# Eight expert chunks sent between w_out's pieces, w_mod's row blocks issued by GpSimd, gate2 summed among w_out's products

## The chip, the cores and the metric

The program runs on one core of a Trainium2 chip. The metric is the device time of one execution in microseconds; the figure for a kernel is the median of its runs. All weights lie in HBM and are read once per execution, in float32.

## The reference, cut to what matters

One layer of a decoder trunk on 256 tokens of width 2048:

```
mod  = silu(c) @ w_mod + b_mod            # 6 rows of 2048: shift1 scale1 gate1 shift2 scale2 gate2
h    = rmsnorm(x) * g1 * (1 + scale1) + shift1
proj = h @ w_in                            # four head groups A, B, C, D
y    = concat(norm(A), norm(B), norm(C), norm(D))      # conv, window attention, state space, stick-breaking
x    = x + gate1 * (y @ w_out)
h    = rmsnorm(x) * g2 * (1 + scale2) + shift2
x    = x + gate2 * moe(h)                  # router: 1 of 4 groups, 2 of its 4 experts; 16 experts in all
out  = rmsnorm(x) * final_g
```

`w_mod` is 2048 x 12288. Its first 4096 columns (shift1, scale1) are needed before everything else and are read by columns. The other 8192 are read as 32 row blocks of 128 x 4096, 16 for gate1 and shift2, 16 for scale2 and gate2. `w_out` is 2048 x 2048, and each expert has 24 MiB of weights.

## The kernel before, in words

The kernel is written as one program for each engine, with semaphores between them. SBUF holds six weight slots of 2 MiB (`NSLOT`). The work has three stages.

First stage (to about 163 us): SyncE loads w_mod's columns and part of w_in, VectorE forms the column sums, TensorE the first products.

Second stage, the trunk (about 163 to 547 us): the table `STEPS` gives TensorE and ScalarE their order, `DVE_STEPS` VectorE's. In `STEPS`, ("g", group, half) is a half of an input projection (1.5 or 2 MiB of w_in), ("wo", n, half) a half of 512 output columns of w_out (2 MiB), ("N", n) the sum of squares of a group's norm, ("B1", n) to ("B3", n), ("C0"...) and ("D1"...) are parts of the mixers, ("M", n) sums a row block's accumulator over partitions, ("R", n) is a part of the router. In `DVE_STEPS`, ("mods", n) takes n row blocks of w_mod: `modulate` multiplies a block by a column of cond and adds it to an accumulator, one instruction of 4096 elements for each block. ("X", n) adds the mixed output to x.

Weights of this stage go to slots 0 and 1 in turn, row blocks of w_mod to slots 2 and 3 in turn, and slots 4 and 5 serve as scratch of the mixers. `stream()` writes one list, `ITEMS`, of all transfers of the first two stages, in which `MODS_BEHIND` places the row blocks behind pieces of w_in and w_out. SyncE walks through the list: for each item it waits until the item that was in the slot before is used, and then issues the transfer. So a row block that waits for its slot holds back all pieces behind it.

Third stage (from about 558 us): 16 experts, 12 chunks of 2 MiB each, through eight slots (`eslot`). Chunk m of the whole row waits for the eighth chunk before it (`slot_used`); the first eight wait for what used their place in the trunk. They are issued behind the last item of the list. The place that w_out's last pieces use, and the accumulators of gate1 and gate2, become expert slots too.

Between the second and the third stage lies the routing: logits, softmax, choice of two experts (VectorE, small instructions), a count by TensorE (`r_pos`), one-hot tables (VectorE), and the gather of the first expert's tokens (TensorE). `keep_busy(n)` issues n products whose result nobody reads.

Line numbers of the kernel before: L823 products of ("g"), L858 router, L846 `keep_busy`, L900 ("N"), L979 ("M", 0) and ("M", 3), L989 ("M", 1) and ("M", 2), L1042 products of ("wo"), L1051 `r_pos`, L1066 gather, L1119 gate and up products of an expert, L1276 `modulate`, L1258 every tensor_tensor of VectorE, L411 SyncE's transfers of the trunk, L425 of the experts.

Of the kernel before, what the change touches and what calls it, by code (L numbers as in the profile page):

```python
# [14 lines left out]
ALU = mybir.AluOpType  # L15
# [3 lines left out]
D = 2048  # L19
SEQ = 256  # L20
P = 128
# [53 lines left out]
MODS_BEHIND = {("g", 3, 0): 2, ("g", 3, 1): 3, ("g", 4, 0): 1, ("g", 4, 1): 2, ("g", 5, 0): 1, ("g", 5, 1): 2,  # L75
               ("g", 7, 0): 2, ("g", 7, 1): 2, ("g", 8, 0): 1, ("g", 8, 1): 3, ("g", 9, 0): 2, ("g", 9, 1): 2,
               ("wo", 0, 0): 2, ("wo", 1, 0): 2, ("wo", 0, 1): 2, ("wo", 1, 1): 3}
# [23 lines left out]
def stream():  # L101

    items = []
    for g in range(KT // 2):
        items += [("cols", g, 0), ("cols", g, 1), ("first", g)]
    left = [("mod", r, k) for r in (1, 2) for k in range(KT)]
    for s in STEPS:  # L110
        if s[0] in ("g", "wo"):
            items.append(s)
            for _ in range(MODS_BEHIND.get(s, 0)):
                items.append(left.pop(0))
    assert not left
    return items


def trunk(nc, x, c, w_mod, b_mod, norm1_g, norm2_g, w_in, w_out, conv_a_w, gn_a, attn_sinks, gn_b,
# [3 lines left out]
    with ctx:  # L123
# [87 lines left out]
        pgT = [at(HID + 1792 + 512 * u, 4, P) for u in range(2)]  # L211
# [4 lines left out]
        gate1_b = at(ACC_B, D)  # L216
        gate2_h = at(H1 + 3072, 1024)
        EORDER = (4, 5, 2, 3, 0, 1)
        eslot = [i * SLOT for i in EORDER] + [ACC_B, ACC_A]
# [50 lines left out]
        eslot_full = [slot_full[i] for i in EORDER] + [ev("eslot_full"), ev("eslot_full_a")]  # L270
# [23 lines left out]
        def transfers(last, slot):  # L294

            return sum(2 if n < NFIRST else 1 for n in range(last + 1) if slot_of[n] == slot)
# [6 lines left out]
        TRUNK_FILLS = [transfers(NITEMS - 1, s) for s in EORDER] + [0, 0]  # L303
# [8 lines left out]
        def arrived(eng, it):  # L312
            n = where[it]
            eng.wait_ge(slot_full[slot_of[n]], 16 * transfers(n, slot_of[n]))
            return at(slot_of[n] * SLOT, SLOT)
# [48 lines left out]
        def _(sp):  # L364
# [10 lines left out]
            for n, it in enumerate(ITEMS):  # L375
# [5 lines left out]
                if it[0] == "mod":  # L381
                    _, r, k = it
                    src = w_mod[0, k * P:(k + 1) * P, r * 4096:(r + 1) * 4096]
                elif it[0] == "cols":
# [27 lines left out]

            def expert_chunk(m, start):

                j, s = m % 12, m % ESLOT
                if j < 8:

                    w, first, width, adj = (moe_w_gate, moe_w_up)[j % 2], (j // 2) * 512 * FF, FF, ADJ
                else:

                    w, first, width, adj = moe_w_down, (j - 8) * 2 * P * D, D, 1
                run = adj * width
                src = bass.AP(w.tensor, start + first, [[run, P], [P * run, SLOT // run], [1, run]])
                dst = at(eslot[s], SLOT).rearrange("p (k n) -> p k n", n=run)
                sp.dma_start(dst, src).then_inc(eslot_full[s], 16)  # L425


            for m in range(12 * NE):
                if m == 0:
# [1339 lines left out]
```

## Time and profile before

| | us |
|---|---|
| median of 3 runs (1539.91 to 1540.75) | 1539.92 |
| the profiled execution's own time | 1539.68 |
| its span, first to last instruction | 1537.7 |
| around the span (1539.68 - 1537.7) | 1.98 |

TensorE is busy for 94% of the span, VectorE 37%, ScalarE 11%, GpSimd 1%; the mean granted TensorE clock is 0.98 of full speed. The DMA engines move 573.71 MB, 373 GB/s over the span. TensorE's records come in pairs: each float32 product of the program is two of them, and their ends are modelled, so that a group's time includes some 0.15 us in which the next one has begun.

### The profile page before, as it was taken

The numbers are of one execution on the slowest core, as the hardware profiler recorded it, in microseconds if no ns is written. First come the engines' busy times: TensorE is split into PE (matmuls) and PEld (weight loads), VectorE is DVE, ScalarE is ACT, GpSimd is POOL, SyncE is SP. The second block draws the span as 40 slices with busy tenths as digits, with TensorE's granted clock in tenths as the row PEclk, the third lists the DMA queues.
The fourth block names the chain that finished last, engine by engine and source line by source line (L and its number), as shares of the span: only waits on it lengthen the run. The fifth ranks groups of instructions, "written<-read, shape, count | busy, mean of one in ns | idle before, by whom it ended". The sixth has DMA issues, their size and how long they took to land.

```text
span 1537.7 us, 16215 instructions
## 1 busy us (share of the span) xinstructions
PE 1441.9 (94%) x7112; PEld 755.1 (49%) x7112; DVE 564.9 (37%) x754; ACT 175.3 (11%) x317; POOL 14.2 (1%) x22
## 2 busy tenths in 40 slices
PE   4989999989997999999999999899999999999994
PEld 3767878878643555344434334244343443442431
DVE  4776678775863133222221211221212122211113
ACT  3000342111100112001001001011010110100102
POOL 2000000000000000000000000000000000000000
PEclk9999999999998999999999999999999999999998
DMA  9999979886796779999999999999999999999992
GB/s 341 369 364 351 386 293 382 317 348 233 307 362 219 300 291 398 421 420 420 420 421 420 420 421 420 421 419 420 420 411 409 404 421 420 420 421 384 404 416 91
DMA packets 120742, 573.71 MB, mean 373 GB/s; under 512 B 6686, under 2 KB 43690, under 8 KB 66730
## 3 DMA queue, kind: packets, MB, share of 16 engines
q1 hardware_dynamic: 118168, 566.39, 92.0%
q10 hardware_dynamic: 2452, 5.43, 1.0%
q8 instruction: 108, 1.77, 0.5%
q14 instruction: 14, 0.11, 0.0%
HBM read 569.71 MB, written 2.10 MB: 372 GB/s over the span
## 4 chain that ended last, share of the span: by engine, by line
PE 75%; DMA 16%; DVE 5%; SPq 2%; issue 1%; ACT 0%; ACTq 0%; DVEq 0%
PE ps L1119 21%; PE ps L1150 15%; PE ps L823 11%; DMA mem<-in_moe_w_up 11%; PE ps L1066 8%; PE ps L1042 6%; DMA mem<-in_w_mod 4%; PE ps L1087 3%; DVE mem L1310 2%; PE ps L1128 2%; PE ps L787 1%; SPq L389 1%; DVE mem L1276 1%; PE ps L1154 1%; DVE mem L1258 1%
## 5 line engine op out<-in xcount | busy, mean ns | idle before, releaser
L1119 PE MATMUL ps<-mem 128*64 128x512 f32 x2048 | 456.9, 596 | 21.3 <-DMA mem<-in_moe_w_up 18.0
L1119 PEld LDWEIGHTS ps<-mem 128*64 128x64 f32 x2048 | 141.0, 137 | 318.5 <-issue 318.3
L1258 DVE TENSOR_TENSOR mem<-mem,ps 128x1024 f32<-128x1024 f32 (+1 forms) x100 | 100.9, 1038 | 355.3 <-PE ps L1087 186.7
L1150 PE MATMUL ps<-mem 128*64 128x512 f32 x1024 | 226.4, 595 | 0.8 <-ACT mem L711 0.8
L823 PE MATMUL ps<-mem 128*128 128x256 f32 x864 | 189.9, 381 | 1.1 <-ACT mem L549 1.1
L1258 DVE TENSOR_TENSOR mem<-ps,mem 128x512 f32<-128x512 f32 (+4 forms) x88 | 57.1, 681 | 360.1 <-PE ps L1150 208.6
L823 PEld LDWEIGHTS ps<-mem 128*128 128x128 f32 x864 | 163.8, 191 | 24.9 <-ACT mem L549 1.5
L1276 DVE SCALAR_TENSOR_TENSOR mem<-mem 128x4096 f32<-128x4096 f32 x32 | 143.4, 4482 | 31.4 <-DMA mem<-in_w_mod 30.4
L1150 PEld LDWEIGHTS ps<-mem 128*64 128x64 f32 x1024 | 70.9, 137 | 143.2 <-issue 141.8
L1066 PEld LDWEIGHTS ps<-mem 128*128 128x128 f32 x1024 | 123.1, 196 | 15.8 <-issue 13.8
L1066 PE MATMUL ps<-mem 128*128 128x96 f32 x1024 | 128.6, 284 | 0.1
L1042 PE MATMUL ps<-mem 128*128 128x512 f32 x256 | 114.4, 606 | 11.1 <-DMA mem<-in_w_out 11.1
L708 ACT ACTIVATE mem<-ps 128x512 f32<-128x512 f32 x16 | 9.6, 597 | 742.9 <-PE ps L1119 627.0
L1310 DVE SCALAR_TENSOR_TENSOR mem<-mem 128x512 f32<-128x512 f32 x120 | 90.2, 752 | 4.7 <-DVE mem L1310 0.4
L1042 PEld LDWEIGHTS ps<-mem 128*128 128x128 f32 x256 | 49.2, 195 | 71.8 <-issue 71.1
L1087 PE MATMUL ps<-mem 64*128 64x512 f32 x256 | 63.3, 615 | 0.8 <-DVE mem L1258 0.8
L1258 DVE TENSOR_TENSOR mem<-mem 128x512 f32<-128x512 f32 (+10 forms) x108 | 60.8, 585 | 7.2 <-ACT mem L598 3.1
L787 PE MATMUL ps<-mem 128*128 128x256 f32 x256 | 63.0, 397 | 0.0
L787 PEld LDWEIGHTS ps<-mem 128*128 128x128 f32 x256 | 50.0, 198 | 13.7 <-issue 7.6
L692 ACT ACTIVATE mem<-ps,mem 128x96 f32<-128x96 f32 x128 | 43.1, 441 | 51.1 <-PE ps L1066 51.1
L1609 DVE COPY mem<-ps 128x512 f32<-128x512 f32 x16 | 11.1, 692 | 99.2 <-PE ps L1076 99.2
L1087 PEld LDWEIGHTS ps<-mem 64*128 64x128 f32 x256 | 22.1, 186 | 41.7 <-issue 39.7
(256 smaller groups left out, 645.7 us busy)
## 6 DMA issues: line engine op xcount, KB each, us to landing
mem<-in_moe_w_gate SPq DMA_DIRECT2D x64, 2048.0 KB, 23.6
mem<-in_moe_w_up SPq DMA_DIRECT2D x64, 2048.0 KB, 25.8
mem<-in_moe_w_down SPq DMA_DIRECT2D x64, 2048.0 KB, 26.3
mem<-in_w_mod SPq DMA_DIRECT2D x32, 2048.0 KB, 9.4
mem<-in_w_mod SPq DMA_DIRECT2D x32, 1024.0 KB, 12.8
mem<-in_w_in SPq DMA_DIRECT2D x12, 2048.0 KB, 13.4
mem<-in_w_out SPq DMA_DIRECT2D x8, 2048.0 KB, 11.0
mem<-in_w_in SPq DMA_DIRECT2D x8, 1544.0 KB, 10.2
```

The costliest lines, as they stand in the source:

```text
L692: ins = nc.scalar.activation(xg[e % 2][:, kt, :], src[:, kk, 0:CAP], ACT.Identity, scale=a2[:, kt:kt + 1], bias=sh2[:, kt:kt + 1])
L787: ins = mm(ps[:, m * SEQ:(m + 1) * SEQ], wq[:, m * P:(m + 1) * P], h1T[:, k, :], start=(k == 0 and m % 2 == 0), stop=(k == KT - 1 and m % ...
L823: ins = mm(two[:, m * SEQ:(m + 1) * SEQ], w[:, kk, m * P:(m + 1) * P], h1T[:, k, :], start=(k == 0 and m % 2 == 0), stop=(k == KT - 1 and ...
L1042: ins = mm(bank(2 * (n % 2) + t), yT[:, kt, t * P:(t + 1) * P], w[:, kk, :], start=(half == 0 and kk == 0), stop=(half == 1 and kk == 7))
L1066: ins = mm(o, x1[:, t, feature(kt)], pos1h[:, t, :], start=(t == 0), stop=(t == NT - 1))
L1087: ins = mm(bank(b + 2 * h + t), pgT[e % 2][rows, t, :], y_sb[rows, 512 * p:512 * p + 512], start=True, stop=not full)
L1119: ins = mm(bank(own(e) + m)[XH * hf:XH * hf + XH, :], xg[e % 2][:, kt, 0:XH], ws[m][:, kk, hf * 512:(hf + 1) * 512], start=(kt == 0), stop ...
L1128: ins = mm(bank(own(e) + 2)[XT * c4:XT * c4 + XT, :], xg[e % 2][:, kt, XH:CAP], ws[c4 // 2][:, kk, (c4 % 2) * 512:(c4 % 2 + 1) * 512], sta ...
L1150: ins = mm(bank(own(e) + 1 + q)[XH * h:XH * h + XH, :], hidT[:, f, 0:XH], w[:, f % 2, c0:c0 + 512], start=(f == 0), stop=(f == 7))
L1258: return V.tensor_tensor(o, a, b, op)
L1276: V.scalar_tensor_tensor(acc[r], w, cond[:, k:k + 1], acc[r], ALU.mult, ALU.add).then_inc(mod_used, 1)
L1310: ins = V.scalar_tensor_tensor(a, w[:, r, :], cond[:, k:k + 1], a, ALU.mult, ALU.add)
```

## The change

The list `ITEMS` no longer has the row blocks among the pieces: they stand at its end, SyncE walks only up to them, and GpSimd issues all 32 in order, each when its slot (2 or 3) is free, with two semaphores of their own (`mod_full`). SyncE's list in turn takes the first eight expert chunks in, behind w_out's pieces, as `CHUNKS_BEHIND` says; the eight expert slots stand in another order, so that the first chunks take the places that come free first. The third ("M", 3), which summed gate2 after the logits in four banks, goes; ("G", 0) and ("G", 1) sum its halves through bank 6, among w_out's products, and ScalarE copies each out. `keep_busy(2)` ahead of `r_pos` becomes `keep_busy(8)`. In `DVE_STEPS`, the squares of group C become a step of their own, ("NS", 2), and stand behind one row block instead of three; two more row blocks stand ahead of ("B1", 1), one fewer behind ("X", 0).

```diff
 STEPS
-    ("wo", 1, 1), ("MT", 1), ("wo", 2, 0), ("M", 2), ("R", 0), ("MT", 2), ("wo", 2, 1), ("R", 1), ("wo", 3, 0), ("R", 2),
-    ("wo", 3, 1), ("R", 3), ("M", 3),
+    ("wo", 1, 1), ("MT", 1), ("wo", 2, 0), ("M", 2), ("G", 0), ("R", 0), ("MT", 2), ("wo", 2, 1), ("G", 1), ("R", 1),
+    ("wo", 3, 0), ("R", 2), ("wo", 3, 1), ("R", 3),
 ]
...
-MODS_BEHIND = {("g", 3, 0): 2, ("g", 3, 1): 3, ("g", 4, 0): 1, ("g", 4, 1): 2, ("g", 5, 0): 1, ("g", 5, 1): 2,
...
+CHUNKS_BEHIND = {("wo", 1, 1): (0,), ("wo", 2, 0): (1,), ("wo", 2, 1): (2,), ("wo", 3, 0): (3, 4),
+                 ("wo", 3, 1): (5, 6, 7)}
...
+    items += [s for s in STEPS if s[0] in ("g", "wo")]
+    return items + [("mod", r, k) for r in (1, 2) for k in range(KT)]
...
-        EORDER = (4, 5, 2, 3, 0, 1)
-        eslot = [i * SLOT for i in EORDER] + [ACC_B, ACC_A]
+        eslot = [4 * SLOT, 5 * SLOT, ACC_B, 2 * SLOT, 3 * SLOT, ACC_A, 0, SLOT]
...
+            def first_chunk(m):
+
+                if m < 2:
+                    sp.wait_ge(ev("N_scaled"), 4)
+                elif m == 2:
+                    sp.wait_ge(ev("M_summed1"), 1)
+                elif m == 5:
+                    sp.wait_ge(ev("M_summed3"), 2)
+                else:
+                    slot = {3: 2, 4: 3, 6: 0, 7: 1}[m]
+                    sp.wait_ge(*used(ITEMS[last_in(slot, NITEMS)]))
+                expert_chunk(m, expert_at(0) * EXPERT)
...
+            pool.wait_ge(slot_full[slot_of[NFIRST - 1]], 16 * transfers(NFIRST - 1, slot_of[NFIRST - 1]))
+            for it in mods:
+                _, r, k = it
+                slot = slot_of[where[it]]
+                pool.wait_ge(*used(ITEMS[last_in(slot, where[it])]))
+                nc.gpsimd.dma_start(at(slot * SLOT, SLOT), w_mod[0, k * P:(k + 1) * P, r * 4096:(r + 1) * 4096])\
+                  .then_inc(mod_full[mod_no[it] % 2], 16)
...
+                elif k == "G":
+
+                    pe.wait_ge(mod_used, 32)
+                    pe.wait_ge(ev("M_out0"), 1)
+                    if n == 1:
+                        pe.wait_ge(ev("M_out3"), 1)
+                    for h in range(2):
+                        ins = mm(bank(6)[XH * h:XH * h + XH, :], ones[:, 0:XH],
+                                 acc[2][:, D + 1024 * h + 512 * n:D + 1024 * h + 512 * n + 512], start=True, stop=True)
+                    ins.then_inc(ev("M_summed3"), 1)
...
                     if n in (1, 2):
+                        pe.wait_ge(ev("M_out3"), 2)
                         router(n - 1)
...
-            keep_busy(2)
+            keep_busy(8)
             pe.wait_ge(ev("r_sel"), 1)
```

SyncE's transfers from w_out's second piece to the first chunks of the experts; `128x4096` is a row block of w_mod, `128x8x512` a piece of w_out, `128x2x2048` an expert chunk. Before:

```order
L411 DMA mem<-in_w_out 128x8x512
L411 DMA mem<-in_w_mod 128x4096 x2
L411 DMA mem<-in_w_out 128x8x512
L411 DMA mem<-in_w_mod 128x4096 x2
L411 DMA mem<-in_w_out 128x8x512
L411 DMA mem<-in_w_mod 128x4096 x3
L411 DMA mem<-in_w_out 128x8x512 x4
L425 DMA mem<-in_moe_w_gate 128x2x2048
L425 DMA mem<-in_moe_w_up 128x2x2048
```

The same queue in the changed kernel, from w_out's first four pieces on:

```order
L432 DMA mem<-in_w_out 128x8x512 x4
L384 DMA mem<-in_moe_w_gate 128x2x2048
L432 DMA mem<-in_w_out 128x8x512
L384 DMA mem<-in_moe_w_up 128x2x2048
L432 DMA mem<-in_w_out 128x8x512
L384 DMA mem<-in_moe_w_gate 128x2x2048
L432 DMA mem<-in_w_out 128x8x512
L384 DMA mem<-in_moe_w_up 128x2x2048
L384 DMA mem<-in_moe_w_gate 128x2x2048
L432 DMA mem<-in_w_out 128x8x512
L384 DMA mem<-in_moe_w_up 128x2x2048
```

The row blocks have left this queue, and one or two expert chunks stand behind each of w_out's last five pieces.

VectorE from the second half of the state-space mixer (`C_mixed`) to the scaling of its norm (`N_root`), with the semaphores waited for; `128x4096` is `modulate`. Before:

```order
L1436 SCALAR_TENSOR_TENSOR mem<-mem,ps 128x128 x3
L1276 SCALAR_TENSOR_TENSOR mem<-mem 128x4096 [waits bias_in2,slot_full2]
L1276 SCALAR_TENSOR_TENSOR mem<-mem 128x4096 [waits mod_used,slot_full3]
L1276 SCALAR_TENSOR_TENSOR mem<-mem 128x4096 [waits mod_used,slot_full2]
L1258 TENSOR_TENSOR mem<-mem 128x1024 [waits group_out,C_y]
L1258 TENSOR_TENSOR mem<-mem 128x1024 [waits dve_link]
L1479 RECIPROCAL mem<-mem 128x256 [waits N_root]
```

The same place in the changed kernel:

```order
L1453 SCALAR_TENSOR_TENSOR mem<-mem,ps 128x128 x3
L1289 SCALAR_TENSOR_TENSOR mem<-mem 128x4096 [waits bias_in2,mod_full0]
L1271 TENSOR_TENSOR mem<-mem 128x1024 [waits group_out,C_y]
L1271 TENSOR_TENSOR mem<-mem 128x1024 [waits dve_link]
L1289 SCALAR_TENSOR_TENSOR mem<-mem 128x4096 [waits mod_used,mod_full1]
L1491 RECIPROCAL mem<-mem 128x256 [waits N_root]
```

The two products that give the squares of group C (`128x1024`) stand behind one row block instead of three, and one row block has moved behind them; the third is taken later.

TensorE from the last part of the router (the `128x16` products) to the count of the choices (the last row, `r_pos`). Before:

```order
L1012 MATMUL ps<-mem 128x128 x8
L846 MATMUL ps<-mem 128x512
L858 MATMUL ps<-mem 128x16 x8
L979 MATMUL ps<-mem 128x512 x4
L846 MATMUL ps<-mem 128x512 x2
L1051 MATMUL ps<-mem 128x16
```

The same place in the changed kernel:

```order
L1025 MATMUL ps<-mem 128x128 x8
L853 MATMUL ps<-mem 128x512
L865 MATMUL ps<-mem 128x16 x8
L853 MATMUL ps<-mem 128x512 x8
L1065 MATMUL ps<-mem 128x16
```

Where four sums of gate2 and two unread products stood, eight unread products stand now. The sums have gone to two places behind ("wo", 2, 0) and ("wo", 2, 1), as two products of `64x512` at each.

## Rows read from the trace of the kernel before

**Rows 1.** The page's first line.

```profile
span 1537.7 us, 16215 instructions
```

**Rows 2.** Waits of TensorE: who waited for whom, us in total, times, longest.

```profile
PE ps L1119 <- DMA mem<-in_moe_w_up: 18.0, 16, 2.0
...
PE ps L1042 <- DMA mem<-in_w_out: 11.1, 2, 8.9
...
PE ps L900 <- DVE mem L1258: 7.0, 1, 7.0
```

**Rows 3.** TensorE's timeline: start, us, what, records, [idle before, releaser].

```profile
254.38 1.89 PE L900 MATMUL ps<-mem 128*128 128x256 f32 x8
...
329.99 3.78 PE L900 MATMUL ps<-mem 128*128 128x256 f32 x8 [7.01 <-DVE mem L1258]
333.56 14.24 PE L823 MATMUL ps<-mem 128*128 128x256 f32 x64
```

**Rows 4.** VectorE's timeline from 310 to 330 us.

```profile
310.05 9.07 DVE L1276 SCALAR_TENSOR_TENSOR mem<-mem 128x4096 f32<-128x4096 f32 x2
323.05 4.49 DVE L1276 SCALAR_TENSOR_TENSOR mem<-mem 128x4096 f32<-128x4096 f32 x1 [3.94 <-DMA mem<-in_w_mod]
327.45 2.48 DVE L1258 TENSOR_TENSOR mem<-mem 128x1024 f32<-128x1024 f32 x2
```

**Rows 5.** TensorE's timeline from 451 to 492 us.

```profile
451.54 13.97 PE L1042 MATMUL ps<-mem 128*128 128x512 f32 x32 [2.24 <-DMA mem<-in_w_out]
465.34 0.99 PE L996 MATMUL ps<-mem 128*128 128x4 f32 x8
475.22 16.77 PE L1042 MATMUL ps<-mem 128*128 128x512 f32 x32 [8.88 <-DMA mem<-in_w_out]
```

**Rows 6.** SyncE's issues in order of time: the last row blocks.

```profile
443.26 19.22 SPq L411 DMA_DIRECT2D mem<-in_w_mod  x3
```

**Rows 7.** The page's groups: busy us, mean ns of one; idle before, its releaser.

```profile
L1119 PE MATMUL ps<-mem 128*64 128x512 f32 x2048 | 456.9, 596 | 21.3 <-DMA mem<-in_moe_w_up 18.0
...
L1276 DVE SCALAR_TENSOR_TENSOR mem<-mem 128x4096 f32<-128x4096 f32 x32 | 143.4, 4482 | 31.4 <-DMA mem<-in_w_mod 30.4
```

**Rows 8.** TensorE's timeline from 548 to 562 us.

```profile
548.35 5.37 PE L979 MATMUL ps<-mem 128*128 128x512 f32 x8 [0.63 <-DVE mem L1530]
553.56 1.88 PE L846 MATMUL ps<-mem 128*128 128x512 f32 x4
555.27 0.29 PE L1051 MATMUL ps<-mem 128*128 128x16 f32 x2
...
558.36 4.01 PE L1066 MATMUL ps<-mem 128*128 128x96 f32 x32
```

**Rows 9.** VectorE's timeline: the last choice, whose second instruction is `r_sel`.

```profile
554.24 0.64 DVE L1258 TENSOR_TENSOR mem<-mem 128x32 f32<-128x32 f32 x3
```

**Rows 10.** A stretch of 2 us: stretch, length, PE, PEld, DVE, ACT, POOL, clock, DMA, GB/s.

```profile
550.00:552.00 2.00, 2.00 (x4) 0.68 (x2) 1.70 (x12) 0.00 (x0) 0.00 (x0) 0.50 1.00 426
```

**Rows 11.** SyncE's issues: the ninth to twelfth expert chunk.

```profile
566.00 12.87 SPq L425 DMA_DIRECT2D mem<-in_moe_w_down  x4
```

**Rows 12.** VectorE's timeline at ("B1", 1): its first and its last instructions.

```profile
382.34 0.42 DVE L1447 SCALAR_TENSOR_TENSOR mem<-mem,ps 128x256 f32<-128x256 f32 x1 [11.89 <-PE ps L953]
...
392.61 1.83 DVE L1258 TENSOR_TENSOR mem<-mem 128x512 f32<-128x512 f32 x2
```

**Rows 13.** TensorE's timeline: ("g", 7, 0), and the first transpose of ("B2", 1).

```profile
256.48 14.06 PE L823 MATMUL ps<-mem 128*128 128x256 f32 x64
...
396.15 0.27 PE L962 MATMUL ps<-mem 128*128 128x128 f32 x1
```

**Rows 14.** The page's DMA issues: transfers, KB each, median us to landing.

```profile
mem<-in_w_mod SPq DMA_DIRECT2D x32, 2048.0 KB, 9.4
```

**Rows 15.** w_mod's transfers by line: ns to issue, first and last start.

```profile
L411 SPq DMA_DIRECT2D mem<-in_w_mod x32: 327/328/581, 149.7 to 462.2; - x32
```

**Rows 16.** SyncE's issues: the piece for ("g", 7, 0).

```profile
242.52 0.38 SPq L411 DMA_DIRECT2D mem<-in_w_in  x1
```

More of the change, by code:

```diff
@@ L210, in trunk @@
         hidT = at(HID + 1024, 8, CAP)
-        pgT = [at(HID + 1792 + 512 * u, 4, P) for u in range(2)]
+        pgT = [at(H1 + 3072 + 512 * u, 4, P) for u in range(2)]
         assert HID + 2816 <= XG + 5888
@@ L294, in transfers @@
         def transfers(last, slot):
-            return sum(2 if n < NFIRST else 1 for n in range(last + 1) if slot_of[n] == slot)
+            return sum(2 if n < NFIRST else 1 for n in range(last + 1) if slot_of[n] == slot and ITEMS[n][0] != "mod")
         def expert_fills(m):
             return m // ESLOT + 1
-        TRUNK_FILLS = [transfers(NITEMS - 1, s) for s in EORDER] + [0, 0]
+        TRUNK_FILLS = [0 if s is None else transfers(NITEMS - 1, s) for s in (4, 5, None, 2, 3, None, 0, 1)]
         MAIN_FILLS = [TRUNK_FILLS[s] + len(range(s, 12 * NE, ESLOT)) for s in range(ESLOT)]
@@ L411, in _ @@
                 sp.dma_start(dst, src).then_inc(slot_full[slot], 16)
[L413 to L429, printed above, removed]
-                    sp.wait_ge(ev("N_scaled"), 4)
-                elif 2 <= m < 6:
-                    sp.wait_ge(*used(ITEMS[last_in(EORDER[m], NITEMS)]))
-                elif m == 6:
-                    sp.wait_ge(ev("x1_ready"), 4)
-                elif m == 7:
-                    sp.wait_ge(ev("M_summed3"), 1)
-                elif m >= ESLOT:
-                    sp.wait_ge(main["slot_used"], m - ESLOT + 1)
+                for m in CHUNKS_BEHIND.get(it, ()):
+                    first_chunk(m)
+            for m in range(ESLOT, 12 * NE):
+                sp.wait_ge(main["slot_used"], m - ESLOT + 1)
                 expert_chunk(m, expert_at(m // 12) * EXPERT)
@@ L642, in _ @@
                     nc.scalar.activation(gate1_b, bank(4, 4), ACT.Copy).then_inc(ev("M_out0"), 1)
+                elif k == "G":
+                    act.wait_ge(ev("M_summed3"), n + 1)
+                    nc.scalar.activation(gate2_h[:, 512 * n:512 * n + 512], bank(6), ACT.Copy).then_inc(ev("M_out3"), 1)
                 elif k == "M" and n in (1, 2):
@@ L673, in _ @@
             nc.scalar.activation(probs, probs, ACT.Exp).then_inc(ev("r_exp"), 1)
-            act.wait_ge(ev("M_summed3"), 1)
-            for h in range(2):
-                rows = slice(XH * h, XH * h + XH)
-                ins = nc.scalar.activation(gate2_h[rows, :], bank(4 + 2 * h, 2)[rows, :], ACT.Copy)
-            ins.then_inc(ev("M_out3"), 1)
             def take_gathered(L, e):
@@ L968, in _ @@
                     values(t_a, t_b, vB, lambda j, a: n, "B_mixed")
[L969 to L980 removed]
+                elif s == ("M", 0):
+                    pe.wait_ge(mod_used, 16)
+                    pe.wait_ge(ev("N_root"), NORM_NO[1])
+                    pe.wait_ge(ev("B_out"), 2)
+                    for q in range(4):
+                        ins = mm(bank(4 + q), ones, acc[1][:, q * 512:(q + 1) * 512], start=True, stop=True)
+                    ins.then_inc(ev("M_summed0"), 1)
+                elif k == "G":
+                    pe.wait_ge(mod_used, 32)
[6 more added lines that the diff above has]
+                    ins.then_inc(ev("M_summed3"), 1)
                 elif k == "M":
```

66 lines of the change are left out of this document (28 added, 38 removed), and 6 rows, old and new, of the table DVE_STEPS.

## The prediction, made before the changed kernel ran

> **What bounds the kernel now.** I first read how the span of 1537.7 us [rows 1] is filled: TensorE is busy for 94% of it, so a change can gain only where TensorE waits, where its clock is low, or where work leaves its path. So the list of TensorE's waits came next [rows 2]. The largest entry is the third stage's: 18.0 us in 16 waits for the experts' up weights. The two below it are the trunk's: 11.1 us for pieces of w_out and 7.0 us for VectorE. Then I went to the timelines at these two places.
>
> The 7.0 us stand at 323 us. TensorE wants to sum the squares of group C ("N", 2), and they come late: it is idle for 7.01 us, and the sum then takes 3.78 us [rows 3], where the same sum at 254 us took 1.89 us. VectorE shows why [rows 4]: behind the last step of the mixer it takes three row blocks, 310.05 to 327.5 us, the third of them after a wait of 3.94 us for its transfer, and only then the two products that TensorE waits for (2.48 us).
>
> The 11.1 us are two waits for w_out, 2.24 and 8.88 us [rows 5]. SyncE's issues name the cause [rows 6]: from 443.26 to 462.48 us SyncE hands out three row blocks, one at a time as their slots come free. The piece of w_out for 475 us stands behind them in the same list. Its slot had been free since the products of ("wo", 0, 1) ended, before TensorE began at 451.54 us. After that wait 32 records take 16.77 us instead of 13.97 us.
>
> So in the trunk the list of transfers, not the bandwidth, makes TensorE wait.
>
> **The change part by part.**
>
> *Squares of group C.* In the changed order VectorE takes one row block (4.48 us [rows 7]), 310.05 to 314.5 us, then the squares, 317.0 us. TensorE needs them at 322.98 us (329.99 less 7.01). The wait goes with 6 us to spare, and so does the low clock behind it: 7.01 + (3.78 - 1.89) = 8.90 us. It needs the next piece of w_in some 9 us earlier too; SyncE can issue that as soon as its slot is free, when the piece before the last is used. If VectorE were more than 6 us late, the gain would shrink one for one. **-8.9**, between -9.0 and -7.
>
> *w_out's pieces.* No row block stands ahead of them. The piece that was issued at 462.5 us can go out before 451.5 us in the old time, behind one expert chunk at most, and is needed at 466.3 us (465.34 + 0.99, [rows 5]). Both waits and the slow products go: 2.24 + 8.88 + (16.77 - 13.97) = 13.92 us. The cover is at least 14.8 us from the slot's release to need, while the transfer took 12.7 us there (462.5 to 475.2 us, [rows 5, 6]). **-13.9**; if each of the two pieces were still some 2 us late, -10.
>
> *Expert chunks.* Each waits for an event that TensorE or VectorE has passed by then (the norms, the sum of shift2, the last row blocks, gate2's sums), and each w_out piece has at least the 13.97 us of another piece's products, with two chunks ahead of it at most (some 5 us each at the 426 GB/s of [rows 10]). Chunks 3 and 4 could hold back w_out's last piece, since they wait for the last row blocks. VectorE takes the last of these, 4.48 us, behind ("wo", 1, 1), and is done long before the 13.97 us of ("wo", 2, 0) end, whose slot the piece ahead needs anyway. So this costs nothing. It gains nothing either: the ninth chunk was issued at 566.00 us [rows 11], when the first expert released its first slot, and that release, not the first eight chunks, starts the flow on which the later waits for experts hang. The 18.0 us of [rows 2] stay, and the third stage moves as a whole with its first product.
>
> *gate2's sums.* Two groups of four records with 64 columns of output now stand on TensorE's path. By the experts' products of that shape, 456.9 us for 2048 records [rows 7], eight cost 1.78 us. Nothing hides them: TensorE's next products follow directly. That ScalarE must empty bank 6 between them is covered by w_out's products (13.97 us). **+1.8**, between 1 and 3.
>
> *The end of the trunk.* Before, eight records of gate2's sums began at 548.35 us, after a wait of 0.63 us, and four filler records brought TensorE to 555.27 us, where it counts the choices [rows 8]: 12 records in 6.92 us, part of them at the low clock (0.50 in 550 to 552 us, [rows 10]), the level of 1.2 GHz. Now 16 filler records begin at 547.72 us. With the same slow stretch they take 6.92 us and 1.71 us (553.56 to 555.27 us) for four more, and end at 556.35 us: 1.08 us later than before. VectorE's choice is ready at about 554.7 us [rows 9], so the filler, not VectorE, sets the count. The rest to the first gather at 558.36 us is a chain behind the count and moves with it. Without any slow stretch it would be 16 x 0.43 = 6.8 us, 554.8 us with `r_sel`, a gain of 0.5 us; with a slow stretch half as long again, +2. **+1.1**.
>
> *Four row blocks ahead of ("B1", 1)*, where two stood. VectorE waited there for 11.89 us [rows 12]. It ends its softmax at 394.44 us, 1.7 us before TensorE transposes the result at 396.15 us [rows 13]. Two slots mean that the third block's load starts when the first block is done. With the median landing of 9.4 us [rows 14] it ends 13.9 us after the first one, and the fourth, whose load started 4.48 us later, 18.4 us after it. The second block ended 4.48 us after the first, and with the wait the softmax began 16.4 us after it. So it begins 2.0 us late, against 1.7 us of slack. With landings of 12 us it is 2.9 us. **+0.5**, between 0 and 3.
>
> *Row blocks issued by GpSimd.* No row of this trace shows a transfer issued by GpSimd. The nearest is SyncE's own, 9.4 us to landing. A quicker landing gains nothing beyond the terms above; I take the same landing, since waits in one's own queue fall away and the transfers of two queues now share the engines.
>
> The sum: -8.90 - 13.92 + 1.78 + 1.08 + 0.5 = -19.5 us. Against the profiled execution's own 1539.68 us this is 1520.2 us; against the median of the runs, 0.24 us higher, 1520.5 us. I say **1520**.
>
> **The rivals.**
>
> *GpSimd's transfers land late (slower).* The 32 row blocks went out from 149.7 to 462.2 us [rows 15], one per 9.77 us. With two slots, a block can be taken every (landing + 4.48) / 2, so the landing that just holds the old pace is 2 x 9.77 - 4.48 = 15.1 us. At that landing the row blocks end as late as before, and the gain is gone with +1.8 and +1.1 left, 1542.6 us; at 16 us the 32 blocks take 15.2 us longer still, 1558 us. For it: the median of 9.4 us leaves less than 6 us. Against it: 15 us is 1.6 times the median, and VectorE waits for row blocks for only 30.4 us in all [rows 7] while they share a queue. A milder form, 12 us, costs 3 us at ("B1", 1) and some 3 us elsewhere: 1526 us. The Trainium skill speaks for this rival (SBUF — State Buffer, SBUF: two separate sides): descriptors of a transfer issued by GpSimd cannot be written while VectorE holds the port that the two share, so the transfer seems blocked by a VectorE copy. No row here shows it. What it would do in this kernel is worked out from rows: a load is released at the end of one row block and VectorE's next is often another, 4.48 us; held for that long, a landing is 13.9 us, still below 15.1.
>
> *Pieces of w_in are squeezed by row blocks.* When both queues have work, a piece may have to wait for the two row blocks in flight. The tightest piece was issued at 242.52 us [rows 16] and needed at 256.48 us [rows 13], 13.96 us; two row blocks ahead of it at 5 us each (2.1 MB at the 426 GB/s of [rows 10]) beside a landing of 7 us make 17 us, 3 us late. Three pieces of this kind cost 9 us and two spells of low clock of 2 us each: 1533 us. Against it: only one row block, and late in that stretch, falls into the tight ones. The Trainium skill (DMA: Bandwidth & Descriptors, Queues, rings and completion order) has the engines take turns between queues by packets; a row block's rows of 16 KB beside 2 KB of w_in would then favour the row block.
>
> *The change does not remove the waits.* w_out's pieces come late again, behind chunks that share the queue, so that only the squares' 8.9 us are gained: with +3.4 about 1534 us. Against it stand the 14.8 us of cover.
>
> **How the numbers follow.** The forecast, all waits gone and small new ones, has a chance of 0.68, with a range of its own of 1515 to 1525. Mild lateness of row blocks (1526) and squeezed pieces (1533) have 0.16 together, w_out's pieces late again 0.05, GpSimd far too late 0.08; 0.03 is left for no change. The range reaches to 1534 at the upper end, past the squeezed pieces, and to 1514 at the lower (the end of the trunk at -0.5 instead of +1.1, no wait at ("B1", 1), sums of gate2 at 1 us, and an estimate of 3 us for waits in the trunk that an earlier row block shortens). Outside lie some 2 in 10. Faster by more than 0.2% (3 us, about what a measurement of this kernel can tell): 0.89; within 0.2%: 0.03; slower: 0.08.
>
> **What would show it.** In the profile after, TensorE should have no wait for VectorE's products at ("N", 2) and none for w_out; the first of the experts' products should begin near 542.9 us (562.4, where the gather of [rows 8] ends, less 19.5); the stretch from there to the end should last as long as before (975.3 us), with the same waits for up weights. The count of the choices should begin after the filler and not after VectorE. GpSimd's issues should stand where VectorE's row blocks end, with landings below 12 us. I would be wrong if VectorE's idle time before row blocks grew beyond 30 us, if TensorE waited for w_in, or if w_out's pieces were issued later than their slots are released.

## The result and the profile after

The changed kernel takes **1531.26 us** (median of 7 runs, 1527.55 to 1534.08) against 1540.1 us for the kernel before in the same measurement: a ratio of 0.9936, 95% interval 0.9925 to 0.9947. It is faster, by 8.8 us. The forecast was 1520 us, a gain of 19.5 us. The sign is right and the time lies in the stated range of 1514 to 1534 us, but 10.7 us of the gain did not come, and the forecast's own range (1515 to 1525 us) was missed.

The page's first line after answers to [rows 1]; the profiled execution's own time is 1530.0 us.

```profile
span 1527.5 us, 16243 instructions
```

TensorE's waits after, as in [rows 2]:

```profile
PE ps L1133 <- DMA mem<-in_moe_w_up: 16.3, 14, 1.5
...
PE ps L1056 <- DMA mem<-in_w_out: 4.5, 2, 2.8
...
PE ps L893 <- DVE mem L1271: 2.4, 1, 2.4
...
PE ps L969 <- DVE mem L1271: 1.1, 1, 1.1
```

The wait of 7.0 us at the sums of group C is gone, and of the 11.1 us for w_out 4.5 us are left. The row of 2.4 us is new: the second state-space step, ("D2", 0). To see where time was won and lost, take the same instruction in both timelines and subtract the starts. TensorE's timeline after (start, us, what, records, [idle before, releaser]):

```profile
163.44 14.08 PE L830 MATMUL ps<-mem 128*128 128x256 f32 x64 [1.11 <-ACT mem L557]
...
195.49 1.12 PE L893 MATMUL ps<-mem 128*128 128x512 f32 x2 [2.44 <-DVE mem L1271]
...
197.00 1.92 PE L893 MATMUL ps<-mem 128*128 128x512 f32 x2
...
200.72 13.98 PE L830 MATMUL ps<-mem 128*128 128x256 f32 x64
...
328.42 13.98 PE L830 MATMUL ps<-mem 128*128 128x256 f32 x64
...
426.76 3.67 PE L982 MATMUL ps<-mem 128*128 128x512 f32 x8 [0.61 <-issue]
433.21 13.97 PE L1056 MATMUL ps<-mem 128*128 128x512 f32 x32 [2.78 <-DMA mem<-in_w_out]
...
464.63 13.97 PE L1056 MATMUL ps<-mem 128*128 128x512 f32 x32 [1.70 <-DMA mem<-in_w_out]
478.53 1.07 PE L1002 MATMUL ps<-mem 128*32 128x512 f32 x8
...
534.64 1.93 PE L865 MATMUL ps<-mem 128*128 128x16 f32 x16
536.42 7.11 PE L853 MATMUL ps<-mem 128*128 128x512 f32 x16
543.56 0.40 PE L1065 MATMUL ps<-mem 128*128 128x16 f32 x2
...
546.75 4.01 PE L1080 MATMUL ps<-mem 128*128 128x96 f32 x32
```

The counterparts in the kernel before that [rows 3, 8] don't already hold:

```profile
163.77 14.08 PE L823 MATMUL ps<-mem 128*128 128x256 f32 x64 [1.11 <-ACT mem L549]
...
193.21 1.02 PE L886 MATMUL ps<-mem 128*128 128x512 f32 x2
...
196.65 13.98 PE L823 MATMUL ps<-mem 128*128 128x256 f32 x64
...
430.85 3.67 PE L979 MATMUL ps<-mem 128*128 128x512 f32 x8 [0.61 <-issue]
...
491.92 1.07 PE L989 MATMUL ps<-mem 128*32 128x512 f32 x8
...
545.79 1.93 PE L858 MATMUL ps<-mem 128*128 128x16 f32 x16
```

| place | before | after | shift | change since the row above | forecast |
|---|---|---|---|---|---|
| ("g", 3, 0) | 163.77 | 163.44 | -0.3 | | |
| ("g", 4, 0), behind ("D2", 0) | 196.65 | 200.72 | +4.1 | **+4.4** | none |
| ("g", 9, 0), behind ("N", 2) | 333.56 | 328.42 | -5.1 | -9.2 | -8.9 |
| ("M", 0), behind ("B1", 1) | 430.85 | 426.76 | -4.1 | +1.1 | +0.5 |
| ("M", 2), behind ("wo", 2, 0) | 491.92 | 478.53 | -13.4 | **-9.3** | -13.9 |
| last router products, behind gate2's sums | 545.79 | 534.64 | -11.2 | +2.2 | +1.8 |
| count of the choices | 555.27 | 543.56 | -11.7 | -0.6 | +1.1 |
| first gather | 558.36 | 546.75 | -11.6 | +0.1 | 0 |
| end of the span | 1537.7 | 1527.5 | -10.2 | +1.4 | 0 |

Two entries carry nearly the whole difference: a loss at ("D2", 0) that the prediction did not have, and w_out. VectorE's timeline after shows the first: the first and the fifth of the five row blocks ahead of the step, and the step itself.

```profile
160.89 4.48 DVE L1289 SCALAR_TENSOR_TENSOR mem<-mem 128x4096 f32<-128x4096 f32 x1 [12.15 <-DMA mem<-in_w_mod]
...
187.95 4.49 DVE L1289 SCALAR_TENSOR_TENSOR mem<-mem 128x4096 f32<-128x4096 f32 x1 [2.26 <-DMA mem<-in_w_mod]
192.35 1.75 DVE L1372 SCALAR_TENSOR_TENSOR mem<-mem 128x1536 f32<-128x1536 f32 x1
194.14 1.29 DVE L1271 TENSOR_TENSOR mem<-mem 128x512 f32<-128x512 f32 x2
```

The same four in the kernel before:

```profile
157.09 4.48 DVE L1276 SCALAR_TENSOR_TENSOR mem<-mem 128x4096 f32<-128x4096 f32 x1 [8.02 <-DMA mem<-in_w_mod]
...
185.41 4.48 DVE L1276 SCALAR_TENSOR_TENSOR mem<-mem 128x4096 f32<-128x4096 f32 x1 [2.27 <-DMA mem<-in_w_mod]
189.82 1.75 DVE L1355 SCALAR_TENSOR_TENSOR mem<-mem 128x1536 f32<-128x1536 f32 x1
191.60 1.29 DVE L1258 TENSOR_TENSOR mem<-mem 128x512 f32<-128x512 f32 x2
```

Before, VectorE was done at 192.89 us and TensorE began at 193.21 us: 0.3 us of slack. After, the fifth row block lands 2.5 us later, so TensorE waits 2.44 us, and the step then runs slowly: 5.2 us from 195.49 to 200.72 us, where it was 3.4 us (193.21 to 196.65 us).

For w_out, the piece that TensorE wants at 430.4 us (("wo", 0, 1)) was issued at 407.3 us and took 25.8 us to land; the longest before was 18.5 us. What the queues moved from 405 to 415 us, which holds the first 7.7 us of its way (queue: packets, MB, share of the 16 engines), GpSimd's queue first, SyncE's second:

```profile
q0 software_dynamic: 188, 2.82, 71.4%
...
q1 hardware_dynamic: 346, 0.71, 18.2%
```

These sums hide how the two share: 286 of SyncE's 346 packets went out from 412 to 414 us, when GpSimd's queue moved only 29, between two row blocks. Where both have work, as from 416 to 418 us, they move as many packets, one for one, and GpSimd's (0.79 MB in 48) are eight times as large:

```profile
q0 software_dynamic: 48, 0.79, 92.4%
...
q1 hardware_dynamic: 48, 0.10, 12.6%
```

A third transfer travels there too: the load of the layer's input x, 2 MiB, that ScalarE's queue issues at 414.7 us. From 420 to 424 us it took 80.2% of the engines with 163 packets of 8 KB, beside 162 packets of SyncE's queue, 21.9%.

GpSimd's issues, the answer to [rows 14, 15]: ns to issue, first and last start; then us to landing, least, median, most; then VectorE's group, as in [rows 7].

```profile
L506 POOL DMA_DIRECT2D mem<-in_w_mod x32: 530/530/677, 150.0 to 453.3; - x32
...
DMA to landing us min/median/max: 7.5/10.2/15.7
```

```profile
L1289 DVE SCALAR_TENSOR_TENSOR mem<-mem 128x4096 f32<-128x4096 f32 x32 | 143.4, 4482 | 33.0 <-DMA mem<-in_w_mod 32.1
```

### The profile page after: what moved, and what is told of

It is laid out like the page before. It is cut to its first block, busy times and chain, and to the rows that moved or that the text cites. A ratio compares the mean times of both kernels' runs of the same rounds, so it can differ in the third digit from the quotient of the medians.

```text
span 1527.5 us, 16243 instructions
## 1 busy us (share of the span) xinstructions
PE 1442.7 (94%) x7124; PEld 752.4 (49%) x7124; DVE 565.0 (37%) x754; ACT 174.5 (11%) x317; POOL 31.3 (2%) x54
## 4 chain that ended last, share of the span: by engine, by line
PE 71%; DMA 19%; DVE 7%; issue 1%; ACT 1%; SPq 1%; ACTq 0%; DVEq 0%; POOLq 0%
PE ps L1133 21%; PE ps L1164 15%; DMA mem<-in_moe_w_up 11%; PE ps L1080 8%; PE ps L830 8%; DMA mem<-in_w_mod 5%; PE ps L1056 5%; DVE mem L1323 3%; DMA mem<-in_w_out 3%; PE ps L1101 3%; PE ps L1142 2%; DVE mem L1289 1%; DVE mem L1271 1%; PE ps L1168 1%; PE ps L794 1%
## 5 line engine op out<-in xcount | busy, mean ns | idle before, releaser
L1133 PE MATMUL ps<-mem 128*64 128x512 f32 x2048 | 456.7, 596 | 21.1 <-DMA mem<-in_moe_w_up 16.3
L1289 DVE SCALAR_TENSOR_TENSOR mem<-mem 128x4096 f32<-128x4096 f32 x32 | 143.4, 4482 | 33.0 <-DMA mem<-in_w_mod 32.1
L1621 DVE COPY mem<-ps 128x512 f32<-128x512 f32 x16 | 11.1, 692 | 99.9 <-PE ps L1090 99.9
## 6 DMA issues: line engine op xcount, KB each, us to landing
mem<-in_moe_w_gate SPq DMA_DIRECT2D x64, 2048.0 KB, 23.1
mem<-in_w_mod POOLq DMA_DIRECT2D x32, 2048.0 KB, 10.2
mem<-in_w_out SPq DMA_DIRECT2D x8, 2048.0 KB, 13.4
```

The lines of the kernel that those rows point to most:

```text
L1133: ins = mm(bank(own(e) + m)[XH * hf:XH * hf + XH, :], xg[e % 2][:, kt, 0:XH], ws[m][:, kk, hf * 512:(hf + 1) * 512], start=(kt == 0), stop ...
L1289: V.scalar_tensor_tensor(acc[r], w, cond[:, k:k + 1], acc[r], ALU.mult, ALU.add).then_inc(mod_used, 1)
```

## The experiments

All are timed against the kernel before, on one chip for each set: 1541.5 us for the first four kernels, 1540.6 us for the next four, 1541.1 and 1541.4 us for the rest. In the profiles ("g", 3, 0) starts anywhere between 163.4 and 166.2 us, in kernels that are alike up to there, and the stretch from the first gather to the end takes 979.2 to 981.6 us; so an effect of 1 or 2 us is read from the step in which it arises, and the total is only its check.

### Is it the piece of w_in that makes the first row blocks late?

```diff
+                    if it == ("g", 3, 1):
+                        sp.wait_ge(mod_full[1], 16)
```

> The changed kernel, but SyncE holds the second half of the first projection piece of this stage, ("g", 3, 1), back until the second row block of w_mod has landed. Theory of order: the first row blocks land 4 us later than before because that piece of w_in now goes out ahead of them. Then the first two blocks land at about 157 and 162 us instead of 160.9 and 166.3, the wait of 2.44 us ahead of ("D2", 0) and the low clock behind it (1.8 us) go, and the first gather begins at about 542.5 us instead of 546.75: 4 us faster than the changed kernel. Rival, the issuer: transfers issued by GpSimd are slower to land by themselves; then the landings and the wait stay as they are, within 1 us.

1534.62 us (10 runs), ratio 0.9960 (0.9943 to 0.9978). With ("g", 3, 1) held until the second row block has landed, the first two row blocks are there at 158.26 and 163.12 us, 2.6 and 3.2 us earlier than in the change: so they were late because they shared the engines with that piece. But now the piece is late, some 19 us from issue to landing, and the fifth row block comes at 192.4 us. TensorE's timeline: the two waits together cost more than the one they replace.

```profile
182.40 15.77 PE L832 MATMUL ps<-mem 128*128 128x256 f32 x64 [2.80 <-DMA mem<-in_w_in]
...
199.94 1.13 PE L895 MATMUL ps<-mem 128*128 128x512 f32 x2 [1.77 <-DVE mem L1273]
```

### One row block fewer ahead of the first state-space step

```diff
-    ("mods", 5), ("D1", 0), ("mods", 1), ("D2", 0), ...
+    ("mods", 4), ("D1", 0), ("mods", 2), ("D2", 0), ...
```

> The changed kernel, but VectorE takes four row blocks ahead of ("D1", 0) instead of five, and two behind it instead of one. Both theories on the late row blocks expect the wait of 2.44 us ahead of ("D2", 0) to go, as the fourth block was done at 185.7 us and the tensor engine wants the result at 193 us. If nothing later takes the gain back, the first gather begins 4.2 us earlier, at about 542.5 us. Rival: the row block that is moved is late at the next step, or the w_out waits (4.5 us in the changed kernel) grow by what is gained, as the transfers there are limited by the bandwidth; then the gather moves by under 2 us.

1526.62 us (4 runs), ratio 0.9901 (0.9878 to 0.9923). ("D2", 0) starts at 192.93 us without a wait, and the first gather at 543.71 us, 3.0 us before the change's. Of the 4.4 us a new wait takes 1.36 us back, for a piece of w_in that took 20 us to land beside the row blocks:

```profile
197.90 14.05 PE L830 MATMUL ps<-mem 128*128 128x256 f32 x64 [1.36 <-DMA mem<-in_w_in]
```

The loss at ("D2", 0) is thus the order of VectorE's steps: the fifth row block, not the step's own work, is what was late.

### Row blocks in smaller packets

Each row block is sent as two transfers of 1 MiB with runs of 2 KB, to see whether the share of GpSimd's queue hangs on the size of its packets.

```diff
+                for b in range(2):
+                    nc.gpsimd.dma_start(... .rearrange("p (a b n) -> p a b n", b=2, n=512)[:, :, b, :], ...)
```

> The changed kernel, but each row block is two transfers of 1 MiB with contiguous runs of 2 KB, as w_out's pieces have, instead of one with rows of 16 KB. Theory of turns: the DMA engines take turns between queues by packets, so that a queue with packets of 16 KB starves one with 2 KB. Then w_out's piece that took 25.8 us to land takes under 18 us, the two waits for w_out (4.5 us) shrink below 1 us, and row blocks land later than now (median 10.2 us), by 1 to 4 us where a piece of w_in is in flight, so that VectorE waits more for them. Rival, the bandwidth: the engines are busy from 410 to 475 us, and the piece is late because too much is in flight, whatever the packets; then its landing and the waits stay within 1 us.

1545.55 us (10 runs), ratio 1.0021 (1.0004 to 1.0038). Two issues for a row block take 1.5 us of GpSimd instead of 0.53 us, and the row blocks come so late that VectorE holds TensorE up for 5.58 us at ("D2", 0), which shifts everything behind it. The total therefore says nothing of the share, but the queues do. The row blocks' packets did not become as small as the pieces': they hold 3.9 KB on average where they held 15, and the pieces' hold 2.0 KB. From 425 to 428 us, while ("wo", 0, 1) travels, the two queues again move nearly the same number of packets, and their shares go with the packets' size:

```profile
q0 software_dynamic: 186, 0.76, 66.6%
q1 hardware_dynamic: 195, 0.40, 36.9%
```

The piece still took 24.3 us. From 433 to 438 us the load of x, the row blocks and the piece moved 144, 144 and 146 packets, and the load of x, with the largest packets of the three (8 KB), took 58.9% of the engines. At ("wo", 0, 1) the wait falls from 2.78 to 1.29 us, but it comes back at ("wo", 2, 0):

```profile
477.98 16.47 PE L1059 MATMUL ps<-mem 128*128 128x512 f32 x32 [5.83 <-DMA mem<-in_w_out]
```

### All expert chunks behind w_out's last piece

```diff
-CHUNKS_BEHIND = {("wo", 1, 1): (0,), ("wo", 2, 0): (1,), ("wo", 2, 1): (2,), ("wo", 3, 0): (3, 4),
-                 ("wo", 3, 1): (5, 6, 7)}
+CHUNKS_BEHIND = {("wo", 3, 1): (0, 1, 2, 3, 4, 5, 6, 7)}
```

> The changed kernel, but the first eight expert chunks stand behind the last piece of w_out, as in the kernel before. Theory that they gain nothing by standing early: the ninth chunk waits for the first slot that the first expert releases, so the third stage runs as now, with no new wait at the first expert; and the wait of 1.70 us for w_out behind the first chunk goes: 0 to 2 us faster. Rival: the early chunks are what fills the engines, and the first expert now waits for its gate and up weights by 5 us or more.

1532.39 us (4 runs), ratio 0.9937 (0.9913 to 0.9962): the change's own time. The early chunks gain nothing, as forecast, but they are not free: without them the wait of 1.70 us at ("wo", 2, 0) is gone, and only the one at ("wo", 0, 1) is left, 2.67 us. The total does not show it; in this profile the step ("D2", 0) waited for 3.72 us instead of 2.44 us.

### Two filler products instead of eight

```diff
-            keep_busy(8)
+            keep_busy(2)
```

> The change with two filler products, as before, instead of eight at the end of the trunk. Theory (the filler keeps TensorE at full clock until the router's choice is there): the first gather starts 0.5 to 1.6 us later than in the change (1.6 is the difference between the +1.1 forecast and the -0.5 read), a window before the gather shows a granted clock near 0.50, total 1531.5 to 1533. Rival (the choice comes at the same time and the gather's products are too few for the clock to matter): gather at 546.5 to 547, total 1531 as the change.

1534.99 us (4 runs), ratio 0.9953 (0.9936 to 0.9970). From the start of the filler to the count of the choices it is 7.14 us here and in the change (541.55 to 548.69 us, 536.42 to 543.56 us), so the eight fillers end just when VectorE has chosen. What they give is the clock behind: from the count to the gather it is 5.67 us here (548.69 to 554.36 us) and 3.19 us in the change, 2.5 us for the filler. The timeline, and the stretch from 550 to 554 us with its granted clock (0.50, the level of 1.2 GHz; in the change it is 1.00 from 543 to 547 us), after 5.2 us in which TensorE did nothing:

```profile
548.69 0.61 PE L1065 MATMUL ps<-mem 128*128 128x16 f32 x2 [5.17 <-DVE mem L1271]
```

```profile
550.00:554.00 4.00, 4.00 (x9) 2.33 (x10) 2.40 (x14) 0.00 (x0) 0.00 (x0) 0.50 0.00 0
```

The median is 3.7 us above the change's, more than the filler explains. This kernel is the change's up to the filler, and its profile shows the start of the trunk going another way: ("D2", 0) does not wait, but the piece of w_in for ("g", 4, 0) takes 23.1 us to land, TensorE waits 4.26 us for it, and its products then take 17.05 us instead of 13.98 us. Measured as in the table above, the loss at the start is 4.4 us up to ("g", 4, 0) in both profiles, and 3.1 us more behind it in this one.

### Row blocks on SyncE's list again, all else as changed

```diff
+                for _ in range(MODS_BEHIND.get(it, 0)):
+                    md = left.pop(0)
...
+                    sp.wait_ge(*used(ITEMS[last_in(s2, where[md])]))
+                    sp.dma_start(at(s2 * SLOT, SLOT), ...).then_inc(mod_full[mod_no[md] % 2], 16)
```

> The change with its 32 row blocks issued by SP again, behind the same pieces as before. Theory (SP's queue held up behind a row block that waits for VectorE was what made w_out's pieces late, and GpSimd's queue then took the transfer engines from the pieces that it overlaps): no piece of w_out takes more than about 18 us to land, against 25.8, but the pieces are issued late again and TensorE waits some 9 to 13 us for them, against 4.5; gather at 550 to 556; total 1535 to 1540. Rival (the transfer engines are simply full, whoever issues): the piece that took 25.8 us still takes over 22, the waits stay near 4.5, total within 1 us of the change's.

1571.81 us (4 runs), ratio 1.0199 (1.0182 to 1.0216): 40 us slower than the change, much more than either theory said. The longest landing of a piece of w_out falls to 19.0 us, near the 18 us of the first theory. But the price of the old queue was far too low in both: SyncE stands still for 26.13 and 25.35 us (its issues, below) with pieces of w_in behind it, and TensorE waits at ("g", 9, 0), ("g", 10, 0) and ("B2", 1). With VectorE's steps in this order the change does not pay without GpSimd's queue.

```profile
288.67 26.13 SPq L444 DMA_DIRECT2D mem<-in_w_mod  x3
...
338.26 25.35 SPq L444 DMA_DIRECT2D mem<-in_w_mod  x2
```

```profile
PE ps L835 <- DMA mem<-in_w_in: 18.3, 2, 14.1
PE ps L974 <- DVE mem L1276: 13.3, 1, 13.3
```

### The squares of group C alone, on the kernel before

```diff
-    ("C2", 0), ("C1", 1), ("mods", 1), ("C2", 1), ("mods", 3), ("N", 2), ...
+    ("C2", 0), ("C1", 1), ("mods", 1), ("C2", 1), ("mods", 1), ("NS", 2), ("mods", 2), ("N", 2), ...
```

> The kernel before with one part of the change alone: the squares of group C one row block after the C steps, two row blocks ahead of the norm's scaling (order of row blocks and transfers otherwise as before). Theory (the two waits on VectorE at the sums and at the group behind them are a whole 8.9 us on the path): first sums of group C without a wait, the next group of w_in at 325 to 326 instead of 333.6; total 1531 to 1534. Rival (what is won is waited for again at w_out's pieces, which SP issues late): TensorE's waits for w_out grow from 11.1 to 16 us or more, total 1536 to 1540.

1537.93 us (10 runs), ratio 0.9983 (0.9973 to 0.9993): 2.7 us, not 8.9. Neither theory had the place: the gain is given back at the very next piece, ("g", 9, 0), not at w_out, whose waits are 9.2 us. SyncE issued that piece only at 315.9 us, behind three row blocks that took it 26.13 us. TensorE's timeline: the sum without a wait, and 3.77 us of wait and 3.0 us of slow products behind it.

```profile
323.80 1.89 PE L900 MATMUL ps<-mem 128*128 128x256 f32 x8
...
329.46 17.00 PE L823 MATMUL ps<-mem 128*128 128x256 f32 x64 [3.77 <-DMA mem<-in_w_in]
```

### One row block held back, with and without the other two edits

GpSimd's 28th row block waits until ("wo", 0, 1) has landed:

```diff
+                if mod_no[it] == 27:
+                    n2 = where[("wo", 0, 1)]
+                    pool.wait_ge(slot_full[slot_of[n2]], 16 * transfers(n2, slot_of[n2]))
```

First together with the four row blocks and the late chunks of two experiments above:

> Four row blocks ahead of the first D step on VectorE, all eight expert chunks behind the last piece of w_out, and GpSimd holds back one row block (the 28th) until the piece (wo,0,1) has landed. Theory (GpSimd's row blocks slow the piece down): that piece lands in 12 to 18 us instead of 25, its wait of 2.5 us goes to under 0.5, the 1.9 us at (wo,2,0) goes with the chunks; the first gather starts at 539 to 541 against 543.7, total 1522 to 1524. Rival (the bytes of that stretch are what counts): the wait reappears at (wo,1,1) or at the row sums, w_out's waits stay at 2.5 to 4.5, total 1525 to 1527.

**1521.72 us** (4 runs), ratio 0.9874 (0.9857 to 0.9890): faster than both kernels. The first gather starts at 540.22 us, ("wo", 0, 1) lands in 10.9 us, no piece of w_out takes more than 19.3 us, and one wait for w_out is left:

```profile
PE ps L1058 <- DMA mem<-in_w_out: 0.7, 1, 0.7
```

In the 10 us from 405 us, in which the piece travels, the shares of the two queues (SyncE's first) have turned about against the change's:

```profile
q1 hardware_dynamic: 1037, 2.09, 55.2%
q0 software_dynamic: 120, 1.70, 41.0%
```

Then the same without the hold:

> The version with four row blocks ahead of the first D step and all eight expert chunks behind w_out's last piece, without the hold. Theory (the row block that overlaps the piece (wo,0,1) takes the transfer engines from it): the piece lands in 22 to 26 us, TensorE waits 2.3 to 2.8 us for it and nothing at (wo,2,0); the gather starts 1.5 to 2.5 us later than in the version with the hold (540.2), total 1523.5 to 1525. Rival (with the chunks gone the stretch has room, and the hold was worth nothing): no wait over 1 us for w_out, gather at 540 to 540.7, total 1521.5 to 1523.

1526.51 us (4 runs), ratio 0.9901 (0.9880 to 0.9922). The piece takes 25.7 us again, and TensorE waits 2.74 us and runs its products in 15.67 us instead of 13.94 us. The total is even 1.5 us above what the theory said. Of the 4.5 us between the gathers here and with the hold, 0.9 us arose before ("g", 3, 0); the hold is worth the other 3.6.

```profile
431.32 15.67 PE L1055 MATMUL ps<-mem 128*128 128x512 f32 x32 [2.74 <-DMA mem<-in_w_out]
```

And the hold alone on the change:

> The change with the hold alone: GpSimd holds back the 28th row block until the piece (wo,0,1) has landed; VectorE's order and the expert chunks as in the change. Theory (that row block on GpSimd's queue is what slowed the piece): it lands in 12 to 18 us instead of 25.8, its wait of 2.8 us is gone, the wait at (wo,2,0) stays near 1.7 and the one at the second D step near 2.4; the gather starts 2 to 3 us earlier at a like start of the first stage, total 1528 to 1529.5. Rival (the held row block is missed later): a wait for VectorE at the row sums or a longer one at (wo,2,0) takes the gain back, total 1530.5 to 1532.

1533.43 us (4 runs), ratio 0.9954 (0.9938 to 0.9970). The rival holds, at a total still above its own: the wait at ("wo", 0, 1) is gone, and the one at ("wo", 2, 0) grows from 1.70 to 4.56 us. That piece goes out 2.1 us earlier now, while GpSimd's next row blocks go out within 1 us of the old times, and it takes 20.2 us to land instead of 17.3 us. That it meets more of them and of the two expert chunks is the likely reason, and no run shows it by itself. Some of the total is not the hold's: ("D2", 0) waited for 3.18 us in this profile instead of 2.44 us.

```profile
465.36 16.29 PE L1059 MATMUL ps<-mem 128*128 128x512 f32 x32 [4.56 <-DMA mem<-in_w_out]
```

### Three row blocks ahead of ("B1", 1) in the fastest version

```diff
-    ("B1", 0), ("mods", 4), ("B1", 1), ("A", 0), ("mods", 2), ("N", 0), ...
+    ("B1", 0), ("mods", 3), ("B1", 1), ("A", 0), ("mods", 3), ("N", 0), ...
```

> The version with four row blocks ahead of the first D step, the chunks last and one row block held, and now three row blocks instead of four ahead of (B1,1), the fourth behind it. Theory (the fourth row block is what TensorE waits for at (B2,1)): that wait of 1.04 us goes, the first gather starts 0.8 to 1.2 us earlier, total 1520.5 to 1521. Rival (the norm of group 0 comes 2 to 4 us later and the next norm's squares with it): a wait for VectorE at the sums of group 1 or at (wo,0,1), total 1521.5 to 1524.

1531.05 us (5 runs), ratio 0.9931 (0.9917 to 0.9946): the wait of 1.04 us at ("B2", 1) goes as expected, but the first gather comes 5.6 us later (545.78 us) and the median is 9 us higher (the profiled executions are 6.9 us apart). The rival's sign is right, its place and size are not: the row block that is put off is loaded in the stretch of w_out instead, beside ("wo", 0, 1), and TensorE waits for the two pieces behind that one.

```profile
442.75 13.97 PE L1058 MATMUL ps<-mem 128*128 128x512 f32 x32 [1.40 <-DMA mem<-in_w_out]
...
461.56 16.08 PE L1058 MATMUL ps<-mem 128*128 128x512 f32 x32 [4.00 <-DMA mem<-in_w_out]
```

## Why the prediction was wrong, step by step

**The step that failed** is the price of nothing for the new places of the transfers: "Row blocks issued by GpSimd ... I take the same landing", and with it "no row block stands ahead of them" at w_out and "this costs nothing" for the chunks. The median landing (10.2 us) was indeed near the old 9.4 us. What the step did not price is what a row block does to a piece that travels at the same time. The list of before kept the two apart, at the price of SyncE's standstill; two queues let them meet, and then GpSimd's takes most (2.82 MB against 0.71 MB from 405 to 415 us): while both have work the packets go one for one, and its own are eight times as large. That the row block is the cause is shown by holding one back: the share turns about, and with the chunks out of the way the waits for w_out fall to 0.7 us. What the load of x adds behind 415 us was not varied in any run.

*Squares of group C*: -9.2 measured, -8.9 forecast; right. But the reason given, that SyncE can issue the next piece as soon as its slot is free, holds only with the row blocks off SyncE's list: alone on the kernel before the edit gave 2.7 us. The sum counted it as a term of its own, and it was not one.

*w_out's pieces*: mis-sized, -9.3 for -13.9. The long wait of [rows 5] went, as forecast: SyncE's standstill was its cause. The two that took its place are 2.78 and 1.70 us: row blocks meet ("wo", 0, 1), and an expert chunk meets ("wo", 2, 0). The cover of 14.8 us was there: ("wo", 2, 0) was issued at 447.2 us and needed at 462.9 us. But it had been held against a landing of 12.7 us, and beside the other queue and the chunks the piece took 17.3 us.

*The missing term*, +4.4 at ("D2", 0): the same cause at the first row blocks, which meet ("g", 3, 1). The rows of VectorE with 0.3 us of slack stood in the trace before; I looked for slack at ("B1", 1), where row blocks were added, and not where they only changed queue. Row blocks beside them make pieces of w_in late as well: the longest landing of one is 29.9 us, where it was 16.8 us before. The piece for ("g", 4, 0) takes 22.3 us, which in the change lies hidden behind the wait at ("D2", 0); where that wait is absent, TensorE waits for this piece, for 1.36 us with one row block fewer ahead and for 4.26 us in the run with two fillers.

*Expert chunks*: no gain, right; no cost, wrong by 1.7 us. *gate2's sums*: +2.2 for +1.8, in its bounds. *("B1", 1)*: +1.1 for +0.5, in its bounds; its own working, 2.0 us late against 1.7 us of slack, gives only 0.3. *End of the trunk*: -0.6, the bound named for "without any slow stretch" (the granted clock is 1.00 from 536 to 543 us); taking the six added fillers out costs 2.5 us, all of it clock. *Third stage*: +1.4 us, within the spread of 2.4 us seen over these profiles. The waits for up weights stay (16.3 us).

*Rivals.* "Pieces of w_in are squeezed by row blocks" (1533 us) had the mechanism and nearly the time; it had been given a share of 0.16 with another. It named w_in alone, and in the change's profile the victims that cost time were ("D2", 0) and pieces of w_out; TensorE's wait for w_in, which the prediction named as a sign of being wrong, came in the run with two fillers. Its landing of 17 us was too short: the pieces that were late took from 20 us up. Beside it the rule of the Trainium skill (DMA: Bandwidth & Descriptors, Queues, rings and completion order), that a DMA engine goes round the queues by packets, agrees with this trace wherever both queues have work: 48 packets against 48 from 416 to 418 us, of 16 KB and 2 KB each.

"GpSimd far too late" did not happen: the median landing is 10.2 us, and the longest, 15.7 us, stands at the edge at which the rival would begin. That edge had been worked out as 15.1 us, by 32 intervals between the first and the last of 32 issues; there are 31, which gives 15.7 us. The other rule of the Trainium skill that was named there (SBUF — State Buffer, SBUF: two separate sides), of GpSimd's transfers held up while VectorE has the port that the two share, leaves no mark here: the median landing is 0.8 us above SyncE's 9.4 us, where the prediction had worked out 13.9 us for transfers that are held. Whether `modulate` takes that port, no run shows.

The prediction said that it would be wrong if VectorE's idle time before row blocks grew beyond 30 us: it is 32.1 us. But it was 30.4 us already before [rows 7], so that this sign says little.

## What to carry to other kernels

A wait in one queue can also be what keeps two transfers apart. When transfers move to another queue, list for each stretch what will now travel at the same time, take every consumer's slack there and the size of each transfer's packets, and hold back the one that nobody needs yet: here one held transfer was worth 3.6 us, but only once the stretch was free of the expert chunks. And try each edit of a sum alone: a gain that needs another edit is no term of its own.

## What the runs showed of the hardware

A piece of w_out, 2 MiB, landed in 7.9 us at best. It took 25.8 us beside three row blocks on GpSimd's queue and the load of x on ScalarE's, while the engines moved 391 GB/s in all (405 to 430 us of the change): little bandwidth is lost, it is given to the other transfers. Between queues that had work, it was given packet by packet in turn, and so by the size of a packet: with 48 packets each from 416 to 418 us, rows of 16 KB had 92.4% of the engines and rows of 2 KB 12.6%; with 186 and 195 packets of 4 KB and 2 KB it was 66.6% and 36.9%.

One row block put off into a full stretch cost 5.6 us up to the first gather. That is near its own time on the engines, an estimate of 5 us (2.1 MB at the 426 GB/s of [rows 10]); that it is the same time is not shown.

A wait of 2 to 3 us is not always followed by slow products: behind 2.78 us they took 13.97 us in the change (granted clock 1.00 from 433 to 447 us), behind 2.74 us 15.67 us in the run without the hold (0.89 from 431 to 447 us).
